# Reordering the start of a conditioned hybrid decoder layer: loads first, transposition before modulation, weight pieces of 512 columns

**Trace summary.** One profiled execution on the slowest core, in us unless ns is written; L12 is line 12 of the kernel. 1 busy time (PEld: TensorE's weight loads), 2 busy tenths in 40 slices (PEclk: granted clock), 3 DMA queues, 4 the chain that ended last, 5 costly groups with the idle time before them and its releaser, 6 DMA issues.

```text
span 2400.4 us, 44718 instructions
## 1 busy us (share of the span) xinstructions
PE 2281.7 (95%) x17232; PEld 1906.6 (79%) x17233; DVE 1077.8 (45%) x2772; ACT 447.7 (19%) x906; POOL 246.5 (10%) x337
## 2 busy tenths in 40 slices
PE   6999998999966999999999999999999999999994
PEld 3444466667755898989999999999999999999993
DVE  6499337663665444445434343333333223333222
ACT  2110013551111212121211211111111111111012
POOL 3000000001000111111111111010010000000002
PEclk9999998999987999999999999999999999999997
DMA  9732000002219999999999999887887777767734
GB/s 307 235 106 87 18 1 1 1 2 82 88 44 323 327 327 320 331 317 328 317 304 313 299 310 302 271 252 239 260 261 225 224 225 228 228 208 230 236 84 154
DMA packets 467203, 505.12 MB, mean 210 GB/s; under 512 B 19400, under 2 KB 452248, under 8 KB 467128
## 3 DMA queue, kind: packets, MB, share of 16 engines
q1 hardware_dynamic: 445792, 467.69, 60.6%
q0 software_dynamic: 19216, 35.32, 6.0%
q10 hardware_dynamic: 2120, 1.04, 0.2%
HBM read 491.38 MB, written 47.19 MB: 224 GB/s over the span
## 4 chain that ended last, share of the span: by engine, by line
PE 90%; DVE 4%; SPq 3%; DMA 2%; issue 1%; POOL 0%; ACTq 0%; POOLq 0%; ACT 0%; DVEq 0%
PE bank L1202 50%; PE wide L1525 17%; PE wide L1202 10%; PE bank L1525 4%; PE wide L1491 2%; PE wide L1339 2%; PE bank L1366 1%; SPq L377 1%; PE bank L1381 1%; SPq L356 1%; PE bank L1236 1%; DVE arena L879 1%; DMA ring<-in_w_ada 1%; PE bank L1398 0%; DVE arena L944 0%
## 5 line engine op out<-in xcount | busy, mean ns | idle before, releaser
L1202 PE MATMUL bank<-arena,ring 128*128 128x128 f32 (+6 forms) x8448 | 1173.1, 301 | 2.4 <-ACT arena L712 1.6
L1202 PEld LDWEIGHTS bank<-arena,ring 128*128 128x128 f32 x8448 | 1101.5, 191 | 68.3 <-issue 67.2
L1525 PE MATMUL wide<-ring,arena 128*32 128x256 f32 (+1 forms) x3200 | 421.8, 383 | 0.0
L1525 PEld LDWEIGHTS wide<-ring,arena 128*32 128x32 f32 (+1 forms) x3200 | 332.2, 148 | 74.9 <-issue 5.3
L1160 DVE TENSOR_SCALAR arena<-bank,bias_e 128x256 f32<-128x256 f32 x256 | 123.7, 483 | 536.9 <-PE bank L1202 536.6
L729 ACT ACTIVATE arena<-arena 128x256 f32<-128x256 f32 x256 | 106.6, 416 | 1238.1 <-DVE arena L1160 1238.1
L1121 DVE SCALAR_TENSOR_TENSOR arena<-wide,here,arena 128x512 f32<-128x512 f32 (+3 forms) x91 | 58.7, 645 | 368.4 <-PE wide L1525 368.0
L523 POOL TENSOR_TENSOR settled<-minus_half 1x1 f32<-1x1 f32 x99 | 18.4, 185 | 1386.8 <-DVE arena L1121 860.5
L819 DVE SCALAR_TENSOR_TENSOR arena<-arena,conv_cols 128x1024 f32<-128x1024 f32 x120 | 154.2, 1285 | 4.3
L712 ACT ACTIVATE arena<-wide,ada,scale 128x256 f32<-128x256 f32 x264 | 126.9, 561 | 132.4 <-PE wide L1491 132.4
L1162 DVE TENSOR_SCALAR arena<-bank,bias_e 128x256 f32<-128x256 f32 x256 | 121.5, 475 | 0.0
(11 more groups left out here) (275 smaller groups left out, 1440.0 us busy)
## 6 DMA issues: line engine op xcount, KB each, us to landing
ring<-in_w_gu SPq DMA_DIRECT2D x256, 1024.0 KB, 7.7
ring<-in_w_down SPq DMA_DIRECT2D x128, 1024.0 KB, 5.6
ring<-in_w_ada SPq DMA_DIRECT2D x24, 1024.0 KB, 11.3
ring<-in_w_in SPq DMA_DIRECT2D x10, 1024.0 KB, 8.2
arena<-in_x SPq DMA_DIRECT2D x16, 512.0 KB, 5.6
ring<-in_w_out SPq DMA_DIRECT2D x4, 1024.0 KB, 5.2
xn_rows<-arena SPq DMA_DIRECT2D x8, 512.0 KB, 2.6
sum_rows<-arena SPq DMA_DIRECT2D x8, 512.0 KB, 2.6
```

The source lines that it names most:

```text
L1202: ins = M.matmul(ps, w, m, start=i == 0, stop=i == len(pairs) - 1)
L1525: ins = M.matmul(ps[bank_q][at:at + m, col:col + PIECE], actT[:, k, token:token + m], w[:, k, :], start=k == 0, stop=k == FT - 1)
```

**Old kernel.**

| | before |
|---|---|
| median of 3 runs | 2402.75 us (2402.19 to 2403.43) |
| profiled execution | 2402.19 us, span 2400.4 us |
| mean granted TensorE clock | 0.978 |
| TensorE busy | 2281.7 us (95%) |
| VectorE busy | 1077.8 us (45%) |
| ScalarE busy | 447.7 us (19%) |
| GpSimd busy | 246.5 us (10%) |
| chain that ended last | PE 90%, DVE 4%, SPq 3%, DMA 2% |
| traffic | 505.12 MB, mean 210 GB/s |

**Computes.**

```python
mod = (silu(c) @ w_ada + b_ada)                      # 1024 -> 6 * 1024
sh1, sc1, gt1, sh2, sc2, gt2 = split(mod, 6)
h = rms_norm(x, g_mix) * (1 + sc1) + sh1
a, g, q, k, v = split(h @ w_in, [512, 1024, 1536, 2048])
conv_out = silu(layer_norm(depthwise31(a * sigmoid(g)) + conv_b))
attn_out = dilated_attention(rotary(q), rotary(k), v)   # windows (128,1) (512,4) (2048,16)
x = x + gt1 * (concat(conv_out, attn_out) @ w_out)
h2 = rms_norm(x, g_ffn) * (1 + sc2) + sh2
x = x + gt2 * experts_top4_of_32(h2)                 # clamped SwiGLU, 1024 -> 2 * 1024 -> 1024
out = rms_norm(x, g_final)
```

**Modification.** The sync engine no longer waits for the small loads: it issues three of them, then all of `x`, then the pieces of `w_ada`. `x` is transposed without modulation, and ScalarE and VectorE copy it raw into `hT`. The first modulation is computed as the later ones were, with the broadcast `c` on four column quarters of the array (`quarters`), turned by a product with a constant, and applied to `hT` in place. The products for the convolution wait for each block of `hT` by itself. Positions, router weights and router bias are loaded behind the ninth piece of `w_ada`, and the angles and the mask are computed after the modulation. Each ring slot now holds 512 columns of 512 rows, so that a contiguous packet is 2 KB long and not 1 KB; two slots are needed for a product over all rows, and a visit's slots of `w_gu` are freed in fours and not in twos.

```diff
-        ring = sb("ring", [P, RING, KD, PIECE])
+        ring = sb("ring", [P, RING, KQ, HALF])
...
+        tmp = [part(at_y + i * T, T) for i in range(4)]
+        distance = part(at_u + 3 * T, T).bitcast(I32)
+        places = part(at_trig, T).bitcast(I32)
+        junk = part(at_mask, T)
...
         def columns(w, first):
-            return w[:, first:first + PIECE].rearrange("(k p) n -> p k n", p=P)
+            return [w[q * KQ * P:(q + 1) * KQ * P, first:first + HALF].rearrange("(k p) n -> p k n", p=P) for q in range(2)]
 
         def rows(v, n=P):
             return v.rearrange("(q p) -> q p", p=n)
 
-        dense = [(columns(w_ada, i * PIECE), "mod_summed", i + 1) for i in range(8)]
-        ag_pieces = [columns(w_in, first) for first in (0, CH, PIECE, CH + PIECE)]
+        small_rows = [(c, 0, 8), (b_ada, 8, 48), (g_mix, 56, 8), (g_ffn, 64, 8), (conv_b, 72, 4), (conv_ln_g, 76, 4), (conv_ln_b, 80, 4)]
+
+        def pieces(w, first, count, signal, used):
+            return [(src, signal, used(i)) for i in range(count) for src in columns(w, first + i * HALF)]
+
+        dense = pieces(w_ada, 0, 4, "mod_summed", lambda i: 2 * (i + 1))
+        ag_pieces = columns(w_in, 0) + columns(w_in, CH)
         ADA2 = len(dense)
-        dense += [(columns(w_ada, (8 + i) * PIECE), "part_summed", i + 1) for i in range(16)]
+        dense += pieces(w_ada, 4 * HALF, 8, "part_summed", lambda i: i + 1)
         QK = len(dense)
-        dense += [(columns(w_in, 2 * CH + i * PIECE), "qkv_summed", min(4 * (i + 1), 24) if i < 4 else 24) for i in range(6)]
+        dense += pieces(w_in, 2 * CH, 3, "qkv_summed", lambda i: 8 * (i + 1))
         OUT = len(dense)
...
-            sp.wait_ge(S["small_loaded"], 16 * 12)
+            for src, first, n in small_rows[:3]:
+                sp.dma_start(row_a[first:first + n, :], rows(src)).then_inc(S["small_loaded"], 16)
+            for t in range(TT):
+                sp.dma_start(x_in[:, t, :], x[t * P:(t + 1) * P, :]).then_inc(rows_loaded[t], 16)
             for n, (src, _, _) in enumerate(dense):
-                if n < TT:
-                    sp.dma_start(x_in[:, n, :], x[n * P:(n + 1) * P, :]).then_inc(rows_loaded[n], 16)
+                if n == LATE:
+                    sp.dma_start(places, positions.partition_broadcast(P)).then_inc(S["late_loaded"], 16)
+                    sp.dma_start(wr[:, :, :], w_router.rearrange("(k p) n -> p k n", p=P)).then_inc(S["late_loaded"], 16)
+                    sp.dma_start(br[:, :], b_router.partition_broadcast(P)).then_inc(S["late_loaded"], 16)
                 if n == ADA2:
...
-                w, first = (w_gu, (i // 2) * PIECE + (i % 2) * D) if i < 8 else (w_down, (i - 8) * PIECE)
-                return w[bass.ds(e, 1), :, first:first + PIECE].rearrange("a (k p) n -> p (a k) n", p=P)
+                w, first = (w_gu, (i // 4) * HALF + (i // 2 % 2) * D) if i < 8 else (w_down, (i - 8) // 2 * HALF)
+                at = (i % 2) * KQ * P
+                return w[bass.ds(e, 1), at:at + KQ * P, first:first + HALF].rearrange("a (k p) n -> p (a k) n", p=P)
...
-                                    sp.wait_ge(S["pair_summed"], v * FT + 2 * (i // 2 + 1))
+                                    sp.wait_ge(S["pair_summed"], v * FT + 4 * (i // 4 + 1))
...
-            act.wait_ge(S["angles_made"], 1)
-            A.activation(sin_t, tmp[1], ACT.Sin)
-            A.activation(cos_t, tmp[2], ACT.Sin).then_inc(S["sines_made"], 1)
             for t in range(TT):
                 act.wait_ge(rows_loaded[t], 16)
                 if t >= 1:
                     act.wait_ge(S["ssq_made"], t)
-                A.activation(hT[:, 0, :], x_in[:, t, :], ACT.Square, accum_out=ssq[:, t:t + 1]).then_inc(S["ssq_made"], 1)
-
-            act.wait_ge(S["scale1_made"], 1)
-            act.wait_ge(S["ssq_made"], TT)
+                A.activation(junk, x_in[:, t, :], ACT.Square, accum_out=ssq[:, t:t + 1]).then_inc(S["ssq_made"], 1)
             for n in range(0, 2 * KD, 2):
                 g, k = n // KD, n % KD
                 act.wait_ge(S["x_turned"], n + 1)
-                A.activation(hT[:, k, g * HALF:(g + 1) * HALF], half(n % 4), ACT.Identity, scale=scale1[:, k:k + 1],
-                             bias=mod1[:, k:k + 1]).then_inc(S["h_even"], 1)
+                A.copy(hT[:, k, g * HALF:(g + 1) * HALF], half(n % 4)).then_inc(S["raw_even"], 1)
+            for q in (0, 2):
+                act.wait_ge(S["mod_summed"], 2 * q + 2)
+                if q:
+                    act.wait_ge(S["mod_turned"], 1)
+                A.copy(part_sb[0], half(4 + q)).then_inc(S["even_part"], 1)
+            act.wait_ge(S["scale1_made"], 1)
+            for n in range(0, 2 * KD, 2):
+                g, k = n // KD, n % KD
+                act.wait_ge(S["raw_even"], n // 2 + 1)
+                hv = hT[:, k, g * HALF:(g + 1) * HALF]
+                A.activation(hv, hv, ACT.Identity, scale=scale1[:, k:k + 1], bias=mod1[:, k:k + 1]).then_inc(S["h_even"], 1)
+            act.wait_ge(S["angles_made"], 1)
+            A.activation(sin_t, tmp[1], ACT.Sin)
+            A.activation(cos_t, tmp[2], ACT.Sin).then_inc(S["sines_made"], 1)
...
+                if i == 4:
+                    act.wait_ge(S["zeros_made"], 1)
...
+            def take_raw(n):
+                g, k = n // KD, n % KD
+                dve.wait_ge(S["x_turned"], n + 1)
+                V.tensor_copy(hT[:, k, g * HALF:(g + 1) * HALF], half(n % 4)).then_inc(S["raw_odd"], 1)
+
+            for t in range(TT):
+                dve.wait_ge(S["rstd_made"], t + 1)
+                V.tensor_scalar(x_in[:, t, :], x_in[:, t, :], rstd[:, t:t + 1], None, ALU.mult).then_inc(S["x_scaled"], 1)
+                if t >= 4:
+                    take_raw(2 * (t - 4) + 1)
+            for n in range(9, 2 * KD, 2):
+                take_raw(n)
+            for q in (1, 3):
+                dve.wait_ge(S["mod_summed"], 2 * q + 2)
+                if q == 3:
+                    dve.wait_ge(S["mod_turned"], 2)
+                V.tensor_copy(part_sb[1], half(4 + q)).then_inc(S["odd_part"], 1)
+            dve.wait_ge(S["mod_turned"], 4)
+            link(V.tensor_tensor(mod1[:, :], bank[2][:, 0:2 * KD], cols[:, C_ADA:C_ADA + 2 * KD], ALU.add))
+            link(V.tensor_scalar(scale1[:, :], mod1[:, KD:2 * KD], 1.0, None, ALU.add))
+            V.tensor_tensor(scale1[:, :], scale1[:, :], cols[:, C_MIX:C_MIX + KD], ALU.mult).then_inc(S["scale1_made"], 1)
+            dve.wait_ge(S["scale1_made"], 1)
+            for n in range(1, 2 * KD, 2):
+                g, k = n // KD, n % KD
+                dve.wait_ge(S["raw_odd"], n // 2 + 1)
+                hv = hT[:, k, g * HALF:(g + 1) * HALF]
+                V.tensor_scalar(hv, hv, scale1[:, k:k + 1], mod1[:, k:k + 1], ALU.mult, ALU.add).then_inc(S["h_odd"], 1)
+
+            dve.wait_ge(S["x_turned"], 2 * KD)
+            dve.wait_ge(S["late_loaded"], 48)
+            link(V.tensor_copy(tmp[1], places))
...
-            for t in range(TT):
-                dve.wait_ge(S["rstd_made"], t + 1)
-                V.tensor_scalar(x_in[:, t, :], x_in[:, t, :], rstd[:, t:t + 1], None, ALU.mult).then_inc(S["x_scaled"], 1)
-            for i in range(4):
-                dve.wait_ge(S["mod_summed"], 2 * (i + 1))
-                V.tensor_copy(mod_row[:, i * HALF:(i + 1) * HALF], bank[i][0:1, :]).then_inc(S["mod_copied"], 1)
-            dve.wait_ge(S["mod_turned"], 1)
-            link(V.tensor_tensor(mod1[:, :], bank[2][:, 0:2 * KD], cols[:, C_ADA:C_ADA + 2 * KD], ALU.add))
-            link(V.tensor_scalar(scale1[:, :], mod1[:, KD:2 * KD], 1.0, None, ALU.add))
-            V.tensor_tensor(scale1[:, :], scale1[:, :], cols[:, C_MIX:C_MIX + KD], ALU.mult).then_inc(S["scale1_made"], 1)
-            dve.wait_ge(S["scale1_made"], 1)
-            dve.wait_ge(S["ssq_made"], TT)
-            for n in range(1, 2 * KD, 2):
-                g, k = n // KD, n % KD
-                dve.wait_ge(S["x_turned"], n + 1)
-                V.tensor_scalar(hT[:, k, g * HALF:(g + 1) * HALF], half(n % 4), scale1[:, k:k + 1], mod1[:, k:k + 1],
-                                ALU.mult, ALU.add).then_inc(S["h_odd"], 1)
-
+            dve.wait_ge(S["sines_made"], 1)
...
+            def both(n):
+
+                low, high = piece(n), piece(n + 1)
+                return lambda k, first, n=P: (high if k >= KQ else low)[:, k % KQ, first:first + n]
...
-            def mod_sums(first):
-
-                for i in range(8):
-                    w = piece(first + i)
-                    product(bank[i // 2][0:1, (i % 2) * PIECE:(i % 2 + 1) * PIECE],
-                            ((c_act[:, k:k + 1], w[:, k, :]) for k in range(KD))).then_inc(S["mod_summed"], 1)
-
-            def turn_mod():
-
-                pe.wait_ge(S["mod_copied"], 4)
-                for col in range(2 * KD):
-                    ins = M.transpose(bank[2][:, col:col + 1], mod_row[:, col * P:(col + 1) * P], ident[0:1, 0:1])
```

(122 more changed lines are left out.)

13 lines of the change are left out of this document (5 added, 8 removed).

**Forecast.** The prediction took the kernel to be bound by TensorE almost throughout; the first convolution product, near 54 us instead of 64.14, would save 10 us of 2402.75, giving 2392 us, between 2386 and 2400.

**Outcome.** Change in run time: -0.77%.

| | before | after |
|---|---|---|
| median of 4 runs | 2402.47 us (2401.90 to 2403.43) | 2383.90 us (2383.53 to 2384.47) |
| profiled execution | 2402.19 us, span 2400.4 us | 2384.47 us, span 2382.8 us |
| ratio after/before | | 0.9923, 95% interval 0.9908 to 0.9938 |
| mean granted TensorE clock | 0.978 | 0.977 |

A forecast was written before the change was run, and what follows sets the result against it.

The forecast's parts named there:

- TensorE's first product for the convolution: Start of the kernel: this product was to start near 54 us instead of 64.14, moving the end by as much, 10 us.
- The late angles and mask: 26 us of VectorE behind the modulation: convolution starts near 86 us instead of 95, its end keeping some 30 us of slack.
- The four quarter sums with their turns: Before the first product: four sums at 1.86 us each, four turns of about 0.8 and two copies, from about 40 to 52.
- GpSimd's chain of eight reciprocal roots: In the start, the wait that takes over from w_ada: 19.0 us long, from about 16 us to near 34.
- A second term: Start of GpSimd's root chain: at about 16 us, once the small rows are in and ScalarE has squared the first tile.
- the last root near 34 us: End of GpSimd's root chain in the start: near 34 us, after a start at about 16 and 19.0 us of work.
- ready for the quarter sums: TensorE after the last root: the second half of the transposes (4.1 us) and raw copies bring it to about 40 us.
- longer packets bring nothing: Expert visits: TensorE is busy 719.16 of 720 us and never waits for a weight, so no change was expected.
- the fear that this would cost 1 us in each of 32 visits: Narrow visits, DMA fully used: coarser release makes TensorE wait, adding 32 us, giving 2425 us; chance of slower 0.07.

**Why the forecast had the right side and too small a gain.**

**What came as forecast.** The change was expected to act before TensorE's first product for the convolution, with TensorE full from there on and nothing later bound to absolute time. That holds: with the attention mask alone moved back in front of the scaling of `x`, the first product came 12.0 us later and the whole kernel 11.8 us later (2395.66 against 2383.90 us). The late angles and mask did stay off the path behind: the convolution's first multiply started at 83.1 us, where it started at 95.4 us. The four quarter sums with their turns were forecast at 12 us and took 11.2 (37.3 to 48.5 us).

**The step that failed first: GpSimd's chain of eight reciprocal roots was taken over at its old price of 19.0 us.** There is one root for each row tile of `x`, and VectorE scales the tile by it. The chain measured 10.4 us. The 19.0 us (29.3 to 48.3) were not the cost of this work. The chain began late because ScalarE, which feeds it, first waited for VectorE's angles until 26.2 us. It ended late because the tiles of `x` came in between the weights: ScalarE waited 3.1 us for the last one and squared it from 45.3 us on. With angles and mask moved away from the kernel before, the last root still ended at 47.9 us. In between the roots were also slow beside VectorE's mask: an operation of 0.19 us took 0.8 and one of 0.56 took 1.0 to 1.5 us. With the mask put back into the changed kernel, where `x` comes first, the chain took 17.0 us. The Trainium skill, on the page "SBUF — State Buffer", section "SBUF: two separate sides", calls the pair of ports that VectorE and GpSimd share an exclusive lock: an operation of VectorE takes it if it runs in a 2-port mode, or if it has two inputs in SBUF and the GpSimd operation reads SBUF, and the engine that comes second is blocked for the whole instruction. The 0.56 us operation that becomes 1.0 to 1.5 beside VectorE operations of 0.69 and 1.24 us agrees.

A second term erred the other way: the chain was thought to start near 16 us and started at 20.1, because the last small row (`b_gu`) landed at 15.3 us beside the stream of `x`; it landed at 5.9 us with `x` held back. The forecast had the last root near 34 us (its own terms, 16 and 19.0, add up to 35); it came at 30.5. From there TensorE was ready for the quarter sums after 6.8 us and not 6, at 37.3 us and not at 40. With 0.8 us less for the sums and the turns the first product came at 50.1 us, where the terms of the forecast add up to 53.7 and were written as 54.

**The second failed step: "longer packets bring nothing" in the visits to the experts, and no change there.** For most visits it is true. TensorE is busy 719.28 of 720 us in the narrow visits, as before, and freeing four slots at once made it wait nowhere; the fear that this would cost 1 us in each of 32 visits did not come true. But the first visit differs: from the first transpose for it to the first product with `w_down` the kernel took 41.0 us before and 38.2 after (739.5 to 780.5, 725.9 to 764.1), and the 64 records behind took 3.66 instead of 5.61 us. Before, TensorE waited 4.8 us there for a gather and lost clock by it. With 1 KB packets in the changed kernel the stretch took 39.7 us (725.6 to 765.3) and the kernel 2385.41 us against 2383.90. That makes packet length about 1.5 us of the gain, by medians whose intervals overlap and by one trace of each kernel. The rest of the gain in this visit, and 1.2 us between the first v product and the first visit, is not tied to a part of the change. Granted clocks differ there between the traces (0.50 and 0.82 in the first visit's opening), and three other variants with 2 KB packets spread over 36.8 to 37.5 us in the same stretch.

**The main cause of the measured outcome.** Of the 17.6 us between the profiled runs, 14.0 are the earlier first product for the convolution (64.1 to 50.1 us). Two chains of work have to be done before it: `x` is loaded, scaled and transposed, and `c` is multiplied by `w_ada` into the modulation. Before, the last weights landed at 48.3 us and the modulation was ready at 54.5; `x` was scaled at 49.6, about 5 us before it was needed. The change shortened both chains. The largest single part is that VectorE no longer computes the mask before it scales `x`: 11.8 us, but only with the other parts in place.

- With the mask put back in front of the scaling the kernel took 2395.66 us, 11.8 us more. The mask held VectorE until 35.9 us, and only then could it scale `x`; the slower roots on GpSimd cost nothing on top, as the chain of waits does not run over them. The other parts together, the late angles among them, still gained 6.8 us over the kernel before (2402.43 us beside this run).
- With angles and mask late in the kernel before and nothing else changed, it took 2402.48 us against 2402.29 for the one before: the weights still landed at 48.9 us.
- With the loads started early as well, it took 2406.59 us: the small loads landed at 22.0 us beside the stream, and behind them the sums of the modulation into one partition ran for 30.5 us in a row. In the changed kernel the four quarter sums take 7.3 us, and TensorE turns `x` while the weights arrive.
- With `x` and `w_ada` held back in the changed kernel until the small rows had landed it took 2383.76 us: `x` was issued 3.9 us later (5.9 against 2.0 us) and nothing was lost. The other 4.3 us of the earlier start, from 10.2 to 5.9 us, were not tested; the last weights were the path in this run, so they probably count.
- With the modulation ahead of the transposes again, it took 2386.64 us: turning `x` raw is worth 2.7 us.

So it is shown that the late mask brings 11.8 us beside the other parts and nothing without them. What each part on the side of the weights and the modulation brings is not shown: that the quarter sums matter most there is read from the 30.5 and 7.3 us in the traces, not from a run that replaces them alone.

**What to carry to other kernels.**

When a start has two paths of nearly the same length, price each after the change with its other work removed; a part that is worth 12 us last can be worth nothing first. The length of a chain in a trace is not its cost: see first whether its start and its end waited for something else. Durations read from a trace belong to what ran beside them: take GpSimd's small operations from a stretch in which VectorE does what it will do after the change. Before loads are started earlier, look at what had been hidden behind their arrival, and at which small load must land in front of them.

**What the runs showed of the hardware.**

- Small loads suffer beside a stream on another queue. `b_gu` (256 KB), issued at 2.8 us, landed 3.1 us after its issue when `x` was held back and 12.5 us after it beside `x`. The Trainium skill, "DMA: Bandwidth & Descriptors", section "Queues, rings and completion order", has each DMA engine take turns between its queues packet by packet; a small load that shares every engine with the stream agrees with that.
- Packets of 2 KB move more: from 20 to 40 us, with the DMA engines full, the changed kernel moves 386 to 387 GB/s, and the same kernel with 1 KB packets 348 to 349 GB/s. In the narrow visits (780 to 1500 us) 315 GB/s take 0.89 of the DMA engines with 2 KB packets, and 314 GB/s take 1.00 with 1 KB.
- A small operation of GpSimd takes longer beside a long one of VectorE: 1.0 to 1.5 us instead of 0.56 beside operations on 128x1024 in on-chip memory. Beside VectorE's copy of 128x512 out of `bank` at 29.9 us in the changed kernel it stayed at 0.55 us.
- The clock follows the gaps. Where TensorE waited for `w_ada` between quarter sums, one sum took 3.64 us, and 1.85 us in the kernel that runs them back to back: the granted clock was 0.66 over 30 to 60 us in the first, 0.94 in the second. The two durations stand as the levels of 1.2 and 2.4 GHz do.
- A product of `c` into one partition costs TensorE as much as any product of its width: 64 of them, 256 columns each, took 30.5 us, 0.48 us each; 32 products of a full 128 x 128 block by 256 columns took 13.98 us, 0.44 us each.
